# Second expert mixture: DVE copies its lanes' gate and up weights in two pieces a step, in place of four

## The chip, the cores and the metric

The kernel runs on one core of one Trainium2 chip. The metric is the device time of one execution in microseconds (us). Several executions are timed, and one more is taken with the hardware profiler; everything that is said of engines, queues and instructions comes from that one. PE is TensorE (its weight loads are listed as PEld), DVE is VectorE, ACT is ScalarE, POOL is GpSimd and SP is SyncE. The letter q behind an engine's name (PEldq) marks an instruction of that engine's sequencer: reading a register from memory, a branch, register arithmetic.

## What is computed

1024 tokens of width 1024, all in float32, go through two transformer blocks. Each block ends with a mixture of experts, and the change is in the second one. Cut to what matters, with `K` 8, 64 experts of hidden width 256:

```python
def moe_ffn(h, w_router, router_bias, w_gate, w_up, w_down, ...):
    scores = jax.nn.sigmoid((xt @ w_router).astype(jnp.float32))
    ...                                    # 8 of 64 experts for each of 1024 tokens
    def block_ffn(args):                   # a block of tokens that share an expert
        xb, e = args
        return (jax.nn.silu(xb @ w_gate[e]) * (xb @ w_up[e])) @ w_down[e]

    yb = lax.map(block_ffn, (xin, blk_e)).reshape(NB * MOE_BLOCK, D)
    y_assign = yb[dest] * sw[:, None].astype(yb.dtype)
    routed = jax.ops.segment_sum(y_assign, stok, num_segments=T)
    shared = (jax.nn.silu(xt @ ws_gate) * (xt @ ws_up)) @ ws_down
    return (routed + shared).reshape(B, S, D)
```

## The kernel before

Both mixtures use the function `experts`. A block is 128 token rows. In the second mixture it is cut into four lanes of 32 rows (`L` = 4), and each lane may belong to another expert. The routing of these inputs gives 72 blocks. The first mixture has two lanes (`L` = 2).

The weights of an expert are 1 MB each for gate, up and down. SP loads them, expert after expert, into four slots (`w_gu`, `w_dn`); a slot is loaded again as soon as the last block that needs it has been computed. PE can read the slot of lane 0 where it lies. The weights of the other three lanes are copied each step into fixed places (`st_gu`, `st_dn`): ACT copies those of lane 1, DVE those of lanes 2 and 3. The gate and up weights of a lane are 4096 elements a partition, and the copy is cut along the contraction index `c`, which has 8 values. `PIECES` says into how many pieces DVE cuts it (line 1830); ACT always uses two. In the trace DVE's two destinations carry the names `h` and `more`, ACT's has the name `second`.

One step `i` of the loop does this on each engine, in this order:

- PE (`step`, line 1987): the gate and up matmuls of block `i` into `gu_ps` (lines 1998 and 2003). Ahead of the first matmul of each piece it waits until DVE has made the copies of that piece (`g_staged`, line 1995), and ahead of the first and the fifth `c` for ACT's. Then the down matmuls of block `i`-1 (`finish`, lines 2029 and 2034), and then the transposes of block `i`'s hidden rows (`turn_hidden`, line 2014), which wait for `hid`.
- DVE (`step`, line 2146): it waits until the gate and up matmuls of block `i` are done, copies the first piece of block `i`+1 for both lanes (line 2135), then multiplies `hid` of block `i` out of ACT's silu and PSUM (line 2153), copies the other pieces, then the down weights of both lanes of block `i` (line 2143, 2048 elements a partition each), and last transposes the gathered token rows of block `i`+2 (line 2124), for which it waits until they have landed.
- ACT: the silu of block `i` (line 2088), two copies for lane 1 (line 2054), `hid_t` out of PSUM (line 2092), the shares (line 2071), the scaled output rows (line 2080), the down weights of lane 1 (line 2062).
- POOL: it gathers the token rows of a block with four indirect DMAs (line 1466), and adds a block's output rows to the sums in memory with another (line 1942). Of these adds one must have landed ahead of the next: `mark_y` (line 1941) waits for that.

The two lines that set DVE's order are:

```python
                stage_gate_up(es, (0,))                   # line 2151, ahead of hid
                stage_gate_up(es, range(1, PIECES))       # line 2157, behind hid
```

The loop body holds four steps; at every fourth step each engine goes through the loop's branch again. Below, a step is called a loop-end step when PE passes that branch between its transposes and the next gate and up matmuls (`i` = 2, 6, 10, ..., 70), and an ordinary step otherwise.

Of the kernel before, what the change touches and what calls it, by code (L numbers as in the profile page):

```python
# [1796 lines left out]
def experts(nc, G, E, NB, W, rows_d, out_d, loaded, stage, work, by_slot=False, more=None, spent=None, then=()):  # L1797
# [6 lines left out]
    with ph.ctx:  # L1804
# [3 lines left out]
        L = 2 if more is None else 4  # L1808
# [18 lines left out]
            st_dn = {1: work[:, 4:6], 2: stage[:, 4:6], 3: work[:, 6:8]}  # L1827
        y_last = st_dn[1][:, 0, :]
        XT = len(x_t)
        PIECES = L  # L1830
        ON_ACT = 1 if L == 4 else 0
        on_dve = range(1 + ON_ACT, L)
        N_DVE = len(on_dve)
# [83 lines left out]
        def _(pool):  # L1917
# [58 lines left out]
            if not by_slot:  # L1976
                pool.wait_ge(x_ready, n + XT)
                pool.wait_ge(share_ready, n + 1)
                pool.wait_ge(g_staged, n * (PIECES * N_DVE) + PIECES * N_DVE)
                pool.wait_ge(d_staged, n * N_DVE)  # L1980
# [5 lines left out]
        def _(pe):  # L1986
            def step(i, turn, rounds):
# [5 lines left out]
                for c in range(C):  # L1993
                    if c % (C // PIECES) == 0:
                        pe.wait_ge(g_staged, i * (PIECES * N_DVE) + (c * PIECES // C + 1) * N_DVE)
                    if ON_ACT and c % (C // 2) == 0:
# [123 lines left out]
        def _(v):  # L2120
            d = nc.vector

            def turn_x(slot):
                d.transpose(x_t[slot % XT].rearrange("p c (a j) -> p a c j", j=QUARTER),  # L2124
                            xb[:, slot, :, 0:SUB].rearrange("p a (i c) -> p a c i", c=C)).then_inc(x_ready, 1)
# [4 lines left out]
            def stage_gate_up(es, pieces):  # L2130
                slots = [e % W for e in es]
                for h in pieces:
                    cs = slice(h * (C // PIECES), (h + 1) * (C // PIECES))
                    for a, ws in zip(on_dve, slots):
                        d.tensor_copy(st_gu[a][:, :, cs, :], w_gu[:, bass.ds(ws, 1), :, cs, :].rearrange(  # L2135
                            "p o g c n -> p (o g) c n")).then_inc(g_staged, 1)

            def stage_down(b):
                es = experts_of(b)
                v.wait_ge(d_ready, es[-1] + 1)  # L2140
                v.wait_ge(y_ready, b + 1)
                for a, e in zip(on_dve, es):
                    d.tensor_copy(st_dn[a].rearrange("p c n -> p (c n)"),
                                  w_dn[:, bass.ds(e % W, 1)].rearrange("p o c n -> p (o c n)")).then_inc(d_staged, 1)

            def step(i, turn, rounds):
# [7 lines left out]
                if XT == 1:  # L2154
                    v.wait_ge(x_in[1 - slot], (i + 1) // 2 * 64 + 64 if isinstance(i, int) else rounds * 4 + 128)
                    turn_x(1 - slot)
                stage_gate_up(es, range(1, PIECES))
                stage_down(i)
# [6 lines left out]
            v.wait_ge(g_ready, es[-1] + 1)  # L2165
            stage_gate_up(es, range(PIECES))
            for b in range(XT):
# [733 lines left out]
def program(nc, A, out):  # L2901
# [10 lines left out]
    with ExitStack() as ctx:  # L2912
# [18 lines left out]
        with ExitStack() as moe:  # L2931
            moe_state(nc, moe, G, K1, E1, NB1, SUB, 2)
            expert_state(nc, G, W1, A["w_gate"], A["w_up"], A["w_down"])
            logits = moe.enter_context(nc.sbuf_tensor("logits_1", [P, T, GROUPS1 + E1], F32))
            with nc.sbuf_tensor("yb", [P, C, S], F32) as yb:
                G.yb = yb
                G.x2 = second[:]
                G.gate_in = [nc.alloc_semaphore(f"gate_in{i}") for i in range(2)]
                with nc.sbuf_tensor("w_gate", [P, 2, C, D // 4], F32) as w_gate:
                    attention(nc, A, G, qk_d, v_d, mask_d, w_gate)  # L2940
                    merge(nc, A, G, rows1_d, logits[:], w_gate)

            G.w_gu = moe.enter_context(nc.sbuf_tensor("w_gu_1", [P, W1, 2, C, F_EXP], F32))
            G.w_dn = moe.enter_context(nc.sbuf_tensor("w_dn_1", [P, W1, FC, D], F32))
            G.h, G.u = second, first
            route1(nc, A, G, logits[:])
            dispatch(nc, G, K1, E1, NB1, rows1_d)
            with nc.sbuf_tensor("work_1", [P, 1, D], F32) as work:
                experts(nc, G, E1, NB1, W1, rows1_d, y1_d, W1, first[:], work[:], by_slot=True)

        with ExitStack() as moe:
# [37 lines left out]
            with nc.sbuf_tensor("more_2", [P, 5, D], F32) as more:  # L2989
                experts(nc, G, E2, NB2, W2, rows2_d, sum_d, W_EARLY, first[:], second[:], more=more[:],  # L2990
                        spent=spent[:].rearrange("p i n -> p (i n)"), then=[
                        (ln[:, 0], A["ln2_g_2"]), (ln[:, 1], A["ln2_b_2"])])
# [16 lines left out]
```

## Time and profile before

| | |
|---|---|
| median of 3 runs | 3310.26 us (3305.33 to 3311.96) |
| the profiled execution, time | 3302.2 us |
| the profiled execution, span from the first to the last instruction | 3299.9 us |
| PE busy over the span | 2963.0 us (90%) |
| DVE busy over the span | 1822.8 us (55%) |
| ACT, POOL busy over the span | 1202.7 us (36%), 824.5 us (25%) |
| mean granted TensorE clock | 0.952 of full speed |

A busy share is a mean over stages that have different limits; the second mixture takes the stretch from about 2400 us to 3240 us, and DVE is far busier in it than over the whole span. Matmuls of PE overlap: in the stage a group of four (one for each lane) starts every 0.43 us, though each is listed with 0.59 us. In the list of instructions in order of time a bracket behind a row tells how long the engine was idle ahead of it, and which event ended that as the profile infers it: the last update, in that idle time, of any semaphore that the instruction waits for.

### The profile page before, as it was taken

The page shows a single profiled execution, that of the slowest core. Times are in us where ns is not written, and L with a number is a line of the kernel's source. Part 1 is how long each engine was busy: PE and PEld are TensorE (multiplying, and loading weights), DVE is VectorE, ACT ScalarE, POOL GpSimd, SP SyncE. Part 2 cuts the span into 40 slices and gives each one's busy share as a digit, 9 for nine tenths or more (in the row PEclk, how much of TensorE's full clock was granted, in tenths as well). Part 3 has the DMA queues.
Part 4 walks back from the last instruction along what each step waited for, and adds up shares of the span by engine and source line. Part 5 has one row for each costly group of instructions (what it writes and reads, how often), then busy time and mean ns, then how long its engine had stood idle before and what let it go on. Part 6 is the DMA issues. An engine that isn't in the chain of part 4 may idle for free. (4 is left out here: it accounts for less than half of the span.)

```text
span 3299.9 us, 53016 instructions
## 1 busy us (share of the span) xinstructions
PE 2963.0 (90%) x17159; PEld 1407.0 (43%) x17160; DVE 1822.8 (55%) x2799; ACT 1202.7 (36%) x1768; POOL 824.5 (25%) x918
## 2 busy tenths in 40 slices
PE   8999989996999999498959999898889999999992
PEld 4444445553666445232326777344423322222230
DVE  3221234445777312444435777334478887888885
ACT  2222133333545100111113333021157766666774
POOL 1100000000000000144541000000058766767772
PEclk9999999997999999699978999898989999999996
DMA  6221021114122220589952000213179999999996
GB/s 242 85 107 44 0 90 51 51 50 101 52 63 67 71 72 32 221 355 417 416 216 90 26 25 29 89 49 109 67 293 317 340 377 379 316 356 350 342 303 198
DMA packets 188557, 565.56 MB, mean 171 GB/s; under 512 B 25468, under 2 KB 103904, under 8 KB 151296
## 3 DMA queue, kind: packets, MB, share of 16 engines
q1 hardware_dynamic: 146576, 425.10, 34.0%
q0 software_dynamic: 36912, 126.39, 13.2%
q10 hardware_dynamic: 4968, 12.74, 1.0%
q8 instruction: 62, 1.02, 0.1%
q14 instruction: 39, 0.32, 0.0%
HBM read 463.30 MB, written 100.86 MB: 171 GB/s over the span
## 5 line engine op out<-in xcount | busy, mean ns | idle before, releaser
L1561 POOL COPY moe_idx<-moe_slot_idx 128x4 int32<-128x4 int32 x4 | 0.6, 188 | 1804.3 <-DVE moe_slot_idx L1739 1804.3
L1466 POOL DMA_INDIRECT moe_xb<-token_rows,moe_idx x408 | 421.5, 1033 | 108.9 <-issue 95.0
L2135 DVE COPY h<-w_gu 128x1024 f32 (+1 forms) x342 | 266.2, 779 | 235.6 <-PE gu_ps L2003 153.7
L2029 PE MATMUL y_ps<-w_dn,hid_t 128*32 (+1 forms) x768 | 347.1, 595 | 11.4 <-ACT second L2062 7.6
L2034 PE MATMUL y_ps<-h,hid_t 128*32 128x512 f32 (+1 forms) x768 | 347.2, 595 | 0.0
L362 PE MATMUL front<-second,wcol 128*128 128x512 f32 x768 | 330.4, 592 | 4.9 <-ACTq L68 2.5
L2054 ACT ACTIVATE second<-w_gu 128x2048 f32 x146 | 271.3, 1906 | 72.8 <-issue 38.0
L1998 PE MATMUL gu_ps<-w_gu,more 128*32 x576 | 258.6, 603 | 27.3 <-DVE more L2124 15.2
L1998 PE MATMUL gu_ps<-w_gu,scores_mask 128*32 x576 | 256.7, 599 | 14.7 <-DVE h L2135 11.1
L2034 PE MATMUL y_ps<-second,hid_t 128*32 128x512 f32 x1152 | 261.8, 596 | 0.0
L2003 PE MATMUL gu_ps<-second,more 128*32 128x512 f32 x576 | 258.7, 603 | 0.0
L2003 PE MATMUL gu_ps<-h,more 128*32 128x512 f32 x576 | 258.7, 603 | 0.0
L2003 PE MATMUL gu_ps<-more 128*32 128x512 f32 x576 | 258.7, 603 | 0.0
L2003 PE MATMUL gu_ps<-second,scores_mask 128*32 128x512 f32 x576 | 256.9, 599 | 0.0
L2003 PE MATMUL gu_ps<-more,scores_mask 128*32 128x512 f32 x576 | 256.9, 599 | 0.0
L2003 PE MATMUL gu_ps<-h,scores_mask 128*32 128x512 f32 x576 | 256.9, 599 | 0.0
L362 PEld LDWEIGHTS front<-second,wcol 128*128 128x128 f32 x768 | 145.8, 190 | 188.6 <-issue 188.6
L1998 PE MATMUL gu_ps<-w_gu,work 128*64 x384 | 181.0, 627 | 34.4 <-DVE work L2124 31.7
L2135 DVE COPY more<-w_gu 128x1024 f32 x292 | 204.3, 700 | 0.0
L2029 PEld LDWEIGHTS y_ps<-w_dn,hid_t 128*32 128x32 f32 (+1 forms) x768 | 89.4, 117 | 238.0 <-issue 238.0
L2003 PE MATMUL gu_ps<-h,work 128*64 128x512 f32 x384 | 181.1, 627 | 0.0
L1942 POOL DMA_INDIRECT token_sums<-h,idx_y x71 | 169.1, 2381 | 15.0 <-issue 13.2
(494 smaller groups left out, 6143.6 us busy)
## 6 DMA issues: line engine op xcount, KB each, us to landing
w_gu<-in_w_gate_dram SPq DMA_DIRECT2D x96, 1024.0 KB, 11.6
w_gu<-in_w_up_dram SPq DMA_DIRECT2D x96, 1024.0 KB, 14.1
w_dn<-in_w_down_dram SPq DMA_DIRECT2D x96, 1024.0 KB, 15.1
wcol<-in_w_in_dram SPq DMA_DIRECT2D x12, 1024.0 KB, 5.1
qk_by_head<-stage SPq DMA_DIRECT2D x32, 384.0 KB, 4.4
qk<-qk_by_head SPq DMA_DIRECT2D x16, 768.0 KB
expert_rows<-h ACTq DMA_DIRECT2D x24, 512.0 KB, 2.7
w_gu<-in_w_in_dram SPq DMA_DIRECT2D x20, 512.0 KB, 4.2
```

The costliest lines, as they stand in the source:

```text
L362: last = nc.tensor.matmul(ps[:, slot, c, h * BANK:(h + 1) * BANK], wcol[:, k, kc, c * P:(c + 1) * P], G.u[:, kc, h * BANK:(h + 1) * BANK], ...
L1466: g.indirect_dma_start(G.xb[:, slot, a, :], None, pieces, bass.IndirectOffsetOnAxis(ap=G.idx[:, slot, a:a + 1], axis=0)).then_inc(G.xb_in[ ...
L1561: g.tensor_copy(G.idx[:, b, :], G.slot_idx[:, b, :]).then_inc(idx_ready, 1)
L1942: g.indirect_dma_start(out_d, bass.IndirectOffsetOnAxis(ap=idx_y[:, slot:slot + 1], axis=0), y[:, slot, :], None, compute_op=ALU.add).then ...
L1998: nc.tensor.matmul(gu_ps[0:SIZE, slot], x_t[slot % XT][:, c, 0:SIZE], w_gu[:, bass.ds(ws, 1), :, c, :].rearrange("p o g n -> p (o g) n"), ...
L2003: last = nc.tensor.matmul(gu_ps[at, slot], x_t[slot % XT][:, c, at], st_gu[a][:, :, c, :], start=c == 0, stop=c == C - 1)
L2029: nc.tensor.matmul(y_ps[0:SIZE, cs], hid_t[:, c, 0:SIZE], w_dn[:, bass.ds(ws, 1), c, cs].rearrange("p o n -> p (o n)"), start=c == 0, stop ...
L2034: last = nc.tensor.matmul(y_ps[at, cs], hid_t[:, c, at], st_dn[a][:, c, cs], start=c == 0, stop=c == FC - 1)
L2054: s.activation(st_gu[1][:, :, cs, :], w_gu[:, bass.ds(ws, 1), :, cs, :].rearrange("p o g c n -> p (o g) c n"), ACT.Copy).then_inc(act_g_st ...
L2135: d.tensor_copy(st_gu[a][:, :, cs, :], w_gu[:, bass.ds(ws, 1), :, cs, :].rearrange("p o g c n -> p (o g) c n")).then_inc(g_staged, 1)
```

## The change

```diff
@@ -1827,7 +1827,7 @@
         y_last = st_dn[1][:, 0, :]
         XT = len(x_t)
-        PIECES = L
+        PIECES = 2
         ON_ACT = 1 if L == 4 else 0
         on_dve = range(1 + ON_ACT, L)
         N_DVE = len(on_dve)
```

In the first mixture `L` is 2, so `PIECES` stays 2 there and nothing changes. In the second it goes from 4 to 2. All that uses `PIECES` follows: `stage_gate_up` of DVE copies four values of `c` at a time (2048 elements a partition, as two runs of 1024) in place of two, so each step has four such copies in place of eight, two ahead of `hid` and two behind it; PE waits for `g_staged` at `c` = 0 and 4 in place of 0, 2, 4 and 6; the counts of `g_staged` are halved everywhere. What is copied, from where and to where, stays the same.

## Rows read from the trace of the kernel before

**Rows 1.** The page's first line.
```profile
span 3299.9 us, 53016 instructions
```

**Rows 2.** Stretches cut at ends of gate/up groups: length, busy by engine, clock, DMA.
```profile
core 0: us, PE busy (x) PEld busy (x) DVE busy (x) ACT busy (x) POOL busy (x), PEclk, DMA share, GB/s
2412.85:2446.01 33.16, 30.69 (x267) 9.28 (x270) 27.77 (x36) 22.89 (x29) 18.22 (x19) 0.95 0.57 196
2446.01:2504.23 58.22, 54.70 (x494) 17.20 (x490) 49.61 (x61) 39.89 (x50) 43.34 (x45) 1.00 1.03 373
2504.23:2646.97 142.74, 142.11 (x1278) 43.72 (x1274) 125.95 (x155) 104.01 (x130) 109.97 (x117) 1.00 0.95 322
2646.97:2850.50 203.53, 188.12 (x1670) 58.82 (x1666) 166.43 (x205) 135.84 (x170) 138.41 (x155) 0.99 1.01 367
2850.50:2989.20 138.70, 133.85 (x1181) 40.52 (x1176) 116.60 (x144) 96.24 (x120) 99.89 (x109) 0.98 0.98 343
2989.20:3103.32 114.12, 109.21 (x986) 33.89 (x980) 99.71 (x121) 79.76 (x100) 88.19 (x91) 1.00 0.96 330
3103.32:3149.60 46.28, 43.70 (x397) 13.67 (x392) 38.55 (x49) 31.86 (x40) 33.88 (x37) 1.00 1.03 376
3149.60:3226.01 76.41, 76.35 (x690) 23.79 (x686) 69.28 (x85) 55.75 (x70) 61.34 (x64) 1.00 0.86 267
```

**Rows 3.** DVE in order of time: start, length, line, operation, idle time before.
```profile
2436.66 0.40 DVE L2153 TENSOR_TENSOR hid<-act_g,gu_ps 128x256 f32<-128x256 f32 x1
...
2448.44 0.41 DVE L2153 TENSOR_TENSOR hid<-act_g,gu_ps 128x256 f32<-128x256 f32 x1
...
2625.22 0.69 DVE L2135 COPY h<-w_gu 128x1024 f32 x1 [0.72 <-PE gu_ps L2003]
2625.83 0.68 DVE L2135 COPY more<-w_gu 128x1024 f32 x1
2626.43 0.41 DVE L2153 TENSOR_TENSOR hid<-act_g,gu_ps 128x256 f32<-128x256 f32 x1
...
2630.51 1.21 DVE L2143 COPY h<-w_dn 128x2048 f32 x1
2631.64 1.22 DVE L2143 COPY second<-w_dn 128x2048 f32 x1
...
2736.43 1.21 DVE L2143 COPY h<-w_dn 128x2048 f32 x1
...
3184.37 0.40 DVE L2153 TENSOR_TENSOR hid<-act_g,gu_ps 128x256 f32<-128x256 f32 x1
...
3216.52 0.41 DVE L2153 TENSOR_TENSOR hid<-act_g,gu_ps 128x256 f32<-128x256 f32 x1
```

**Rows 4.** PE in order of time: first gate/up matmul of a step, and a transpose.
```profile
2438.93 0.62 PE L1998 MATMUL gu_ps<-w_gu,scores_mask 128*32 x1
...
2450.34 0.61 PE L1998 MATMUL gu_ps<-w_gu,more 128*32 x1 [0.46 <-DVE more L2135]
...
2628.34 0.51 PE L2014 MATMUL h_ps<-ident,hid 128*128 128x128 f32 x2
2628.77 0.62 PE L1998 MATMUL gu_ps<-w_gu,more 128*32 x1
...
3186.25 0.61 PE L1998 MATMUL gu_ps<-w_gu,more 128*32 x1
...
3218.94 0.61 PE L1998 MATMUL gu_ps<-w_gu,scores_mask 128*32 x1
```

**Rows 5.** Line 1989 from 2440 to 3220 us: duration least/median/most, ns.
```profile
L1989 PEldq TENSOR_LOAD <-moe_blk_e x68: 297/304/323, 2449.1 to 3217.7; - x68
```

**Rows 6.** Waits from 2440 to 3220 us: total us, times, longest.
```profile
POOL mark_y L1941 <- DMA token_sums<-h,idx_y: 84.7, 50, 3.4
DVE more L2124 <- DMA moe_xb<-token_rows,moe_idx: 42.9, 28, 2.9
DVE scores_mask L2124 <- DMA moe_xb<-token_rows,moe_idx: 34.0, 21, 2.9
```

**Rows 7.** POOL in order of time.
```profile
2724.41 0.43 POOL L1941 TENSOR_TENSOR mark_y<-tok 128x1 f32<-128x1 f32 x1 [2.92 <-DMA token_sums<-h,idx_y]
...
2736.45 1.25 POOL L1941 TENSOR_TENSOR mark_y<-tok 128x1 f32<-128x1 f32 x1 [2.31 <-DMA token_sums<-h,idx_y]
```

## The prediction, made before the changed kernel was run

> **What bounds the kernel now.** The change touches only the loop of the second mixture, so I cut that stretch into parts and looked at each part's DMA share and length per step first [rows 2]. The eight parts hold 71 steps (3, 5, 13, 17, 12, 10, 4 and 7) and 813.16 us, 11.45 us a step. They are of two kinds. In the third and the last the DMA share is 0.95 and 0.86, PE is busy all the time, and a step takes 142.74/13 = 10.98 and 76.41/7 = 10.92 us: **PE sets the pace.** In the second, the fourth and the seventh the DMA share is 1.01 to 1.03, and a step takes 11.6, 12.0 and 11.6 us: DVE waits 49 times, 77 us in all, until gathered rows have landed, and POOL waits 50 times, 85 us, until the last add to the sums has landed [rows 6]; **the transfers set the pace.** The fifth and the sixth are mixtures. Over the 71 steps 36 take 11.05 us or less, by the distance between the ends of their gate and up groups.
>
> Next I read one quiet step in order of time, on DVE and PE side by side. The gate and up matmuls of the block end near 2624.97; DVE, idle until then, copies the first piece from 2625.22 to about 2626.5 and ends `hid` at 2626.43 + 0.41 = 2626.84 [rows 3]. PE is then in the down matmuls of the block before; the transposes that need `hid` start at 2628.34, and the next gate and up matmuls at 2628.77 [rows 4]. At first sight `hid` is 1.50 us early. That is not its slack.
>
> The distance from the end of `hid` to the first gate and up matmul shows why. In the quiet step it is 1.93 us. In 27 of the 52 ordinary steps behind the first step, those in which `hid` comes late, it lies between 1.46 and 1.54 us, and in none below: 2448.85 to 2450.34 is 1.49 in the first, 3184.77 to 3186.25 is 1.48 in the last. In the 18 loop-end steps it lies between 1.87 and 2.05 us: 2437.06 to 2438.93 in the first, 3216.93 to 3218.94 in the last, and 17 of them are at 1.95 or more, also where `hid` comes early [rows 3, 4]. So PE needs a fixed time from `hid` to its next gate and up group. It is sequencer work: the weight load of the transposes is the instruction that waits for `hid`, and behind it in PE's queue stand the read of the next expert's number (0.30 us by itself, [rows 5]), the register arithmetic on it, and in a loop-end step the branch. None of it starts ahead of that wait. **The slack of `hid` is therefore about 0.45 us in an ordinary quiet step (1.93 less 1.48) and nothing in a loop-end step.**
>
> **The change, part by part.** *Copies behind `hid`.* A pair of 1024-element copies starts 0.61 us apart, a pair of 2048-element copies 1.13 us apart [rows 3]. Eight of the small ones are 4.86 us a step, four of the large ones 4.52: DVE gains 0.34 us a step behind the same data. Where DVE waits for PE or for gathered rows at the end of its step, this buys nothing, and no part of rows 2 has DVE at its limit. Ahead of the first block eight copies lie on the path with nothing beside them, so 0.3 us comes off once.
>
> The Trainium skill, "VectorE: DVE Perf Modes", section "The TRN2 errata — SBUF-src ops pay a fixed extra latency per instruction", says that such an operation pays a fixed cost per instruction and that larger tiles spread it. The two distances agree: twice the elements cost 1.13 us and not 1.22. By that rule alone the sum would be a gain; it is the third rival below.
>
> *`hid`.* Ahead of it now stand two copies of 1.13 us in place of two of 0.61: `hid` ends 2 x (1.13 - 0.61) = 1.04 us later after the start of the first copy. ACT's silu, the other input, is done long before. Of the 1.04 us an ordinary quiet step hides 0.45 and shows 0.57 to 0.59; a loop-end step hides nothing. With 10.87 us for a quiet ordinary step and 10.94 for a loop-end one (read in order of time), PE's floor becomes 11.43 and 11.97 us, 11.57 on average. That is above what 36 steps take now, and below what the steps in the DMA-bound parts take.
>
> *The waits of PE.* It waits at `c` = 0 and 4. In a quiet step the second piece is ready 2.26 + 0.33 + 2.26 = 4.85 us after the first copy's start; the gate and up group would start about 4.1 us after it, and reaches `c` = 4 another 3.4 us on (8 groups of four, 0.43 us each). It is 2.7 us early; if `hid` is late, the group starts late with it, so the cover holds.
>
> *The sum.* I let every step take the longer of its present time and PE's new floor. By the parts of rows 2, in order: +1.7, +0.1, +7.5, +1.5, +6.0, +3.8, +0.5, +4.7, together +25.8. The first step has no down matmuls to hide behind and loses 1.0 more; the 0.3 us ahead of the loop comes off: **+26.5 us**.
>
> *POOL.* `mark_y` stands between the landing of one add and the start of the next. It takes 0.43 us while DVE makes 1024-element copies, and 1.25 us in the one shown that starts right behind the start of a 2048-element copy (2736.43) [rows 3, 7]. After the change nearly all copies beside it are of the long kind. From both sides: nothing, if the landing gets earlier by as much as the queue empties, or 0.5 us in each of the 26 steps of the DMA-bound parts, 13 us. I take half, **+6.5 us**, since the two rows show the delay but not that it reaches the end.
>
> The Trainium skill, "SBUF — State Buffer", section "SBUF: two separate sides", says that a VectorE copy of this kind and a GpSimd operation hold a shared pair of ports by turns, each for its whole instruction. Rows 7 agree for one operation; what a longer hold does to POOL's indirect DMAs no row here shows.
>
> The profiled execution takes 3302.2 us (span 3299.9 [rows 1]), 8.1 us below the median of the three runs, 3310.26. I add the 33 us to the median: 3310.3 + 33 = **3343 us**. Something like 0.2%, 6.6 us, is what a measurement of this kernel can tell from no change.
>
> **The rivals.** *1. Lateness is kept* (chance 0.13). The sum lets PE's longer steps absorb late rows and late weights. If these come later in step with PE, because loads and gathers are issued on its signals, then every step shows its whole shift: 27 ordinary steps with late `hid` x 1.04, 18 loop-end steps x 1.0, 26 others x 0.58, 61 us: 3371. For it: SP issues the loads on PE's signals. Against: with a DMA share of 1.03 the queue is full whenever they are issued. I expect about 45 us, 3355, if it decides.
>
> *2. Lateness is absorbed over whole parts* (0.12). If a part takes the longer of its present total and its floor, single long steps vanish: +1.7, 0, +7.5, 0, +0.1, +1.8, 0, +4.7, 16 us: 3326. With the full 1.50 us that the transposes seem to leave as slack, only late steps would lose, and DMA would take most of that: about 3313; I give this last form 0.06 by itself.
>
> *3. DVE sets the pace, and the change is a gain* (0.05). If the end of DVE's row transposes decided each step, 0.34 us x 71 = 24 us would come off: 3286. It decides if DVE reaches those transposes behind the landing of the rows. Rows 6 speak against it in 49 steps, and in the quiet steps DVE is idle ahead of its first copy (0.72 us in rows 3).
>
> *4. PE's first group waits for the second piece* (0.06). The profile names DVE's copy of the second piece as what ended the idle time before a late group [rows 4]. If that were real, the group would start 0.25 us behind the second of two pieces, at 5.3 us after the end of the last group and not 4.36: a step of 12.4, 71 x 12.4 - 813 = 67 us: 3377. Against it: in loop-end steps the same copies end at the same distance and the group starts half a microsecond later.
>
> That the change doesn't do what it says is no rival: one constant sets copies and counts alike.
>
> **How the numbers follow.** The forecast has 0.58, the rivals 0.13, 0.12 + 0.06, 0.05 and 0.06. The forecast's own range goes from 3334 (+25.8 and a low reading) to 3352 (POOL's 13 us and a high reading). For 8 in 10 it reaches down to rival 2's 3326 less 4 for the spread of the runs, and up to rival 1 with POOL's cost, 3362: 3322 to 3362. Rival 3 gives faster 0.05; the last form of rival 2 gives the same, 0.07 with its edges; slower has 0.88.
>
> **What would show it.** Right: `hid` ends about 2.65 us after the first copy's start (1.62 now); the first gate and up group 1.46 to 1.54 us behind it in nearly all ordinary steps, 2.0 in loop-end ones; steps of 11.43 and 11.97 in the third and last part, a few per cent idle PE there; the second, fourth and seventh part about as long as before; `mark_y` near 1 us. Wrong: quiet steps still at 10.87 (the slack was 1.5 us), groups that start later than 2.1 us behind `hid` (another wait took over), or longer DMA-bound parts (lateness was kept). Also a granted clock below 0.97 in parts that had 1.00: PE idles more, and the clock's cost is in no term here.

## The result, and the profile after

The changed kernel takes 3328.96 us, the median of three runs (3328.94 to 3329.94), against 3310.26 (3305.33 to 3311.96): ratio 1.0061 [1.0041, 1.0081], 18.7 us slower. A repeat with five runs against nine, the last experiment below, gives 1.0072 [1.0058, 1.0085], 24.5 us. The two profiled executions differ by 26.9 us, 3326.8 against 3299.9 [rows 1]:

```profile
span 3326.8 us, 52294 instructions
```

The same eight stretches of the loop, cut at the ends of the same gate and up groups as [rows 2] (length, busy time of PE, PEld, DVE, ACT and POOL with counts, granted clock, DMA share, GB/s):

```profile
2410.91:2447.85 36.94, 32.08 (x269) 9.67 (x270) 27.78 (x24) 22.89 (x29) 19.01 (x20) 0.91 0.54 188
2447.85:2505.84 57.99, 54.70 (x494) 17.23 (x490) 46.63 (x40) 39.89 (x50) 47.07 (x45) 1.00 1.03 371
2505.84:2656.78 150.94, 142.25 (x1279) 44.80 (x1274) 121.07 (x104) 103.56 (x130) 126.17 (x118) 1.00 0.91 310
2656.78:2858.89 202.11, 186.27 (x1671) 58.62 (x1666) 157.61 (x136) 135.60 (x170) 152.69 (x153) 1.00 1.00 364
2858.89:3008.78 149.89, 136.07 (x1180) 41.93 (x1176) 111.76 (x96) 96.05 (x120) 108.45 (x110) 0.97 0.94 324
3008.78:3125.25 116.47, 109.42 (x984) 34.43 (x980) 93.13 (x80) 79.65 (x100) 96.94 (x91) 1.00 0.94 318
3125.25:3171.78 46.53, 43.77 (x396) 13.79 (x392) 37.33 (x32) 31.87 (x40) 37.96 (x36) 1.00 1.03 370
3171.78:3253.20 81.42, 76.60 (x690) 24.12 (x686) 65.04 (x56) 55.74 (x70) 67.57 (x64) 1.00 0.81 251
```

Against [rows 2] the parts change by +3.8, -0.2, +8.2, -1.4, +11.2, +2.4, +0.3 and +5.0, together +29.1 us. In the third and the last PE was busy all the time; now it idles 8.7 and 4.8 us, and a step takes 150.94/13 = 11.61 and 81.42/7 = 11.63 us. The parts with a DMA share above 1 kept their length.

A quiet step and the loop-end step behind it, on DVE in order of time (start, length, line, operation, idle time before):

```profile
2610.54 1.23 DVE L2135 COPY h<-w_gu 128x2048 f32 x1 [1.22 <-PE gu_ps L2003]
2611.68 1.22 DVE L2135 COPY more<-w_gu 128x2048 f32 x1
2612.82 0.41 DVE L2153 TENSOR_TENSOR hid<-act_g,gu_ps 128x256 f32<-128x256 f32 x1
2613.15 1.22 DVE L2135 COPY h<-w_gu 128x2048 f32 x1
2614.29 1.22 DVE L2135 COPY more<-w_gu 128x2048 f32 x1
...
2622.04 1.23 DVE L2135 COPY h<-w_gu 128x2048 f32 x1 [1.48 <-PE gu_ps L2003]
...
2624.32 0.41 DVE L2153 TENSOR_TENSOR hid<-act_g,gu_ps 128x256 f32<-128x256 f32 x1
```

The transposes and the first gate and up matmul of the same two steps, on PE:

```profile
2613.67 0.51 PE L2014 MATMUL h_ps<-ident,hid 128*128 128x128 f32 x2
2614.73 0.61 PE L1998 MATMUL gu_ps<-w_gu,more 128*32 x1 [0.55 <-DVE h L2135]
...
2626.74 0.61 PE L1998 MATMUL gu_ps<-w_gu,scores_mask 128*32 x1 [1.06 <-ACT second L2054]
```

`hid` ends 2613.23 - 2610.54 = 2.69 us behind the start of the first copy (1.62 in [rows 3]). The first gate and up matmul starts 2614.73 - 2613.23 = 1.50 us behind `hid`, in the loop-end step 2626.74 - 2624.73 = 2.01. Over the 68 steps behind the first three the two distances are 1.46 to 1.55 and 1.97 to 2.02 us; quiet steps take 11.46 to 11.54 and 12.0 us. The group starts 0.78 us ahead of the end of the second piece (2614.29 + 1.22 = 2615.51), so it does not wait for it: rival 4 falls. DVE is idle for 1.22 and 1.48 us ahead of its first copy, so its 0.34 us a step buy nothing: rival 3 falls.

POOL's operations from 2440 to 3220 us, by line (count, busy us, mean ns, idle time before and its releasers), first in the kernel before:

```profile
L1466 POOL DMA_INDIRECT moe_xb<-token_rows,moe_idx x272 | 290.1, 1067 | 72.5 <-issue 63.0 <-DMA token_sums<-h,idx_y 0.3
L1942 POOL DMA_INDIRECT token_sums<-h,idx_y x69 | 165.5, 2398 | 14.6 <-issue 13.0 <-ACT share L2071 1.3
...
L1941 POOL TENSOR_TENSOR mark_y<-tok 128x1 f32<-128x1 f32 x68 | 33.8, 497 | 86.9 <-DMA token_sums<-h,idx_y 84.7 <-POOL idx_y L1937 1.4
```

and in the changed one:

```profile
L1466 POOL DMA_INDIRECT moe_xb<-token_rows,moe_idx x264 | 331.8, 1257 | 71.3 <-issue 63.0
L1942 POOL DMA_INDIRECT token_sums<-h,idx_y x66 | 189.5, 2872 | 14.4 <-issue 13.9 <-ACT share L2071 0.2
L1941 POOL TENSOR_TENSOR mark_y<-tok 128x1 f32<-128x1 f32 x66 | 44.0, 666 | 49.6 <-DMA token_sums<-h,idx_y 47.3 <-POOL idx_y L1937 1.4
```

Not `mark_y` alone, but POOL's gathers and adds too became longer; of 292 gathers around the loop 59 take over 1.8 us, before none. What POOL loses there it no longer waits for landings: 84.7 us [rows 6] became 47.3. What decides is the DVE copy that an operation lies beside. Of the changed kernel's gathers in this stretch the 167 with no DVE copy beside them take 0.94 to 1.04 us, as such gathers do in every kernel of this document; the 68 that lie for more than half of their time beside copies of 2048 take 2.07 us on average.

### The profile page after: what moved, and what is told of

Same layout as the page of the kernel before. It is cut to its first block and busy times, and to the rows that moved or that the text cites. A ratio compares the mean times of both kernels' runs of the same rounds, so it can differ in the third digit from the quotient of the medians.

```text
span 3326.8 us, 52294 instructions
## 1 busy us (share of the span) xinstructions
PE 2965.7 (89%) x17159; PEld 1411.2 (42%) x17160; DVE 1788.4 (54%) x2507; ACT 1201.8 (36%) x1768; POOL 887.2 (27%) x918
## 3 DMA queue, kind: packets, MB, share of 16 engines
q10 hardware_dynamic: 4968, 12.74, 1.0%
## 5 line engine op out<-in xcount | busy, mean ns | idle before, releaser
L1466 POOL DMA_INDIRECT moe_xb<-token_rows,moe_idx x408 | 474.4, 1163 | 109.9 <-issue 97.0
L2135 DVE COPY h<-w_gu 128x2048 f32 x196 | 239.2, 1221 | 305.6 <-PE gu_ps L2003 226.6
L1942 POOL DMA_INDIRECT token_sums<-h,idx_y x71 | 203.8, 2870 | 15.7 <-issue 15.1
L2135 DVE COPY more<-w_gu 128x2048 f32 x146 | 178.0, 1219 | 0.0
```

The lines of the kernel that those rows point to most:

```text
L1466: g.indirect_dma_start(G.xb[:, slot, a, :], None, pieces, bass.IndirectOffsetOnAxis(ap=G.idx[:, slot, a:a + 1], axis=0)).then_inc(G.xb_in[ ...
L1942: g.indirect_dma_start(out_d, bass.IndirectOffsetOnAxis(ap=idx_y[:, slot:slot + 1], axis=0), y[:, slot, :], None, compute_op=ALU.add).then ...
```

## The experiments

Each ratio is against the kernel before, run on the same chip beside it; an edit named "before" or "changed" starts from that kernel.

**A later `hid` with short copies.** Before, with two of the four pieces ahead of `hid`:

```diff
-                stage_gate_up(es, (0,))
+                stage_gate_up(es, range(2) if L == 4 else (0,))
...
-                stage_gate_up(es, range(1, PIECES))
+                stage_gate_up(es, range(2 if L == 4 else 1, PIECES))
```

> Four pieces of 1024 elements as in the kernel before, but hid behind the second piece. Theory: hid ends 4 x 0.61 + 0.40 = 2.84 us behind the first copy's start (2.68 with the change), the group starts at 4.6 us behind the last group's end, 5.1 in loop-end steps; steps of 11.6 and 12.2 us, about 0.15 x 71 = 11 us slower than the change: 3335 to 3348. Rival (the longer copies cost): all copies are short, so the time is that of the kernel before, 3303 to 3317.

Measured: 3345.73 us (3343.58 to 3346.32), 1.012 [1.0104, 1.0135]. Four copies of 1024 stand ahead of `hid`, which ends 3.2 us after the group ahead of it (2.93 in the changed kernel); the distance from `hid` to the next group is again 1.46 to 1.53 and 2.0 us, and the third part takes 154.61 us. No gather takes over 1.8 us. DVE waits for gathered rows for only 2.9 us in all. So a late `hid` alone, with every copy as long as before, gives a loss of this kind.

**The way from `hid` to the group.** The transposes of a step stand at the end of PE's step, ahead of the branch and the read of the next expert's number. The edit puts them behind both:

```diff
                 e = pe.value_load(G.blk_e[0:1, 0, bass.ds(i, 1)], min_val=0, max_val=E - 1)
+                if L == 4 and not (isinstance(i, int) and i == 0):
+                    turn_hidden(i)
...
-                turn_hidden(i + 1)
+                if L != 4:
+                    turn_hidden(i + 1)
...
+            if L == 4:
+                turn_hidden(n)
```

On the changed kernel:

> The change, with one more edit on PE: the transposes of the hidden rows stand at the head of the next step, behind the loop's branch and the read of the expert's number, in place of at the end of the step before. Theory: branch and read no longer lie behind hid, only the register arithmetic of the group's addresses does; the gap from hid to the group falls from 1.5 and 2.0 us to about 0.8 in both kinds of step, hid at 2.92 us is then early enough, and quiet steps are 10.87 to 10.95 us with two pieces: 3298 to 3313, some 20 us below the change. Rival (the copies' length, or a wait for the pieces, sets the group's start): the time stays at 3329.

and on the kernel before:

> The kernel before with that same edit on PE. Theory: quiet steps stay at 10.87 us, since hid was hidden there; in the 27 steps with late hid and in loop-end steps the group starts up to 0.7 and 1.2 us earlier, at most 27 us in all, of which the DMA-bound parts give back most: 3290 to 3308. Rival (late groups wait for the second piece, not for PE's own way): late steps stay as they are, 3305 to 3312.

Measured: 3346.44 us (3341.18 to 3350.13), 1.0118 [1.0102, 1.0133], and 3307.99 (3305.42 to 3319.57), 1.0009 [1.0, 1.0018]. The first is a miss by more than 30 us; the second lies at the upper edge of its theory's range and inside its rival's, whose condition failed: late groups did not stay as they were. A late step of the first on DVE (columns as above):

```profile
2606.35 2.08 DVE L2129 STREAM_TRANSPOSE scores_mask<-moe_xb 128x1024 f32<-128x1024 f32 x1 [5.09 <-DMA moe_xb<-token_rows,moe_idx]
...
2610.71 0.41 DVE L2158 TENSOR_TENSOR hid<-act_g,gu_ps 128x256 f32<-128x256 f32 x1
```

and of the same step on PE:

```profile
2611.18 0.50 PE L2017 MATMUL h_ps<-ident,hid 128*128 128x128 f32 x2 [2.92 <-DVE hid L2158]
2611.72 0.61 PE L2000 MATMUL gu_ps<-w_gu,scores_mask 128*32 x1
```

The mechanism is shown: 2611.72 - 2611.12 = 0.60 us behind `hid`, in place of 1.50 (0.59 to 0.69 in the late steps of both kernels), and the steps in which nothing is late are back at 10.87 us. But every second or third step waits for gathered rows instead, here 5.09 us. POOL ahead of them, in order of time:

```profile
2592.81 1.02 POOL L1466 DMA_INDIRECT moe_xb<-token_rows,moe_idx  x1
2594.14 2.36 POOL L1466 DMA_INDIRECT moe_xb<-token_rows,moe_idx  x1 [0.30 <-issue]
2596.80 2.30 POOL L1466 DMA_INDIRECT moe_xb<-token_rows,moe_idx  x1 [0.30 <-issue]
2599.41 1.97 POOL L1466 DMA_INDIRECT moe_xb<-token_rows,moe_idx  x1 [0.30 <-issue]
2601.38 0.20 POOL L1937 COPY idx_y<-moe_slot_row 128x1 int32 x1
2601.74 0.19 POOL L1941 TENSOR_TENSOR mark_y<-tok 128x1 f32<-128x1 f32 x1 [0.16 <-POOL idx_y L1937]
2602.41 1.65 POOL L1942 DMA_INDIRECT token_sums<-h,idx_y  x1 [0.48 <-issue]
```

and DVE's copies beside them:

```profile
2594.02 1.23 DVE L2140 COPY h<-w_gu 128x2048 f32 x1 [1.35 <-PE gu_ps L2005]
2595.16 1.22 DVE L2140 COPY more<-w_gu 128x2048 f32 x1
...
2597.76 1.22 DVE L2140 COPY more<-w_gu 128x2048 f32 x1
...
2600.05 1.21 DVE L2148 COPY second<-w_dn 128x2048 f32 x1
```

The profile names no landing and no signal of another engine that POOL waits for, only its own issues; the four gathers take 7.65 us, against 4 x 1.07 on average before. The first has no copy beside it. The other three end at 2596.50, 2599.10 and 2601.38, each 0.12 us behind the end of a DVE copy (2596.38, 2598.98 and 2601.26). Of 292 gathers 76 take over 1.8 us, with the same edit and short copies 3. **The length of the pieces alone, between these two kernels, is 38 us.** It is a second cost, which the changed kernel hides.

The kernel before has another reason to gain nothing from this edit. Two adds of its fourth part, where I had read the pace of the transfers from the DMA share (the second `mark_y` of [rows 7] stands between them):

```profile
2724.99 2.76 POOL L1942 DMA_INDIRECT token_sums<-h,idx_y  x1 [0.15 <-issue]
...
2737.85 2.46 POOL L1942 DMA_INDIRECT token_sums<-h,idx_y  x1 [0.15 <-issue]
```

In that part an add starts every 11.80 us on average, and a step takes 11.97; `mark_y` starts 11.04 us behind the start of the add ahead of it and has waited for that add to land 16 times of 17. With the early transposes an add starts every 11.84 us. The pace is that of a chain, add, landing, `mark_y`, next add, and PE's way is not in it.

**Long copies with an early `hid`, by two ways.** The changed kernel with the first piece cut at `c` = 2 (copies of 1024 and 3072):

```diff
-        PIECES = 2
+        CUTS = (0, 2, 8) if L == 4 else (0, 4, 8)
+        PIECES = len(CUTS) - 1
...
```

> Two pieces, but cut at c = 2: a pair of 1024-element copies ahead of hid as in the kernel before, a pair of 3072-element copies behind it. Theory (the later hid on PE's fixed way to its next group): hid ends 1.62 us behind the first copy's start, quiet steps are back at 10.87 us, the gap from hid to the group stays 1.46 to 1.54 us (2.0 in loop-end steps). Behind a late hid the group may wait some 0.1 us at c = 2. Time within 0.2% of the kernel before, 3303 to 3317. Rival (the longer copies themselves cost, by what they do to POOL: its gathers went from 1067 to 1257 ns and its adds from 2398 to 2887 ns with the change): these copies are longer still, so the time is at or above that of the change, 3329 or more.

Measured: 3346.66 us (3344.79 to 3348.22), 1.0124 [1.0108, 1.0139]: the rival's outcome. `hid` is back at 1.86 us in quiet steps, and these take 10.87 us, but DVE waits 114.6 us for gathered rows, up to 5.2 us at a time, and steps of 13 to 15 us stand between them.

The changed kernel with `hid` ahead of both pieces:

```diff
-                stage_gate_up(es, (0,))
+                if L != 4:
+                    stage_gate_up(es, (0,))
                 v.wait_ge(silu_done, i + 1)
                 d.tensor_tensor(hid[:], act_g[:], gu_ps[:, slot, 1, :], ALU.mult).then_inc(hid_ready, 1)
+                if L == 4:
+                    stage_gate_up(es, (0,))
```

> The change, with hid ahead of both pieces in place of between them; nothing is changed on PE. hid is then earlier than in the kernel before. Theory of two limits (the late hid sets the changed kernel's steps, and behind it POOL, held up by the longer copies, needs some 11.6 to 12 us a step): quiet steps reach 10.87 us again but gathered rows then come late, POOL hardly waits, and the time is that of the other kernels with long copies and a timely hid, 3335 to 3352. Rival (the late hid is all there is): 3298 to 3312.

Measured: 3324.94 us (3323.44 to 3332.28), 1.0063 [1.005, 1.0076], between the two expectations. `hid` is no longer late, yet the loop takes 831.4 us against 813.16: DVE waits 109.7 us for gathered rows (76.9 in [rows 6]), and POOL waits for landings in only 26.4. In the steps with late rows the group now waits for the first piece, which has moved behind `hid`: it starts 2.57 to 2.68 us behind `hid` there. Undoing the cause that I had predicted brings next to nothing, 1.0063 against 1.0061 and 1.0072, and not 19 to 25 us, since the second cause stands right behind it.

**Relief for POOL.** The copies of the down weights are 2048 long in both kernels. Cut in halves of 1024 (DN is 2 in the second mixture; the counts that PE and POOL wait for are doubled), on the kernel before:

```diff
...
-                    d.tensor_copy(st_dn[a].rearrange("p c n -> p (c n)"),
-                                  w_dn[:, bass.ds(e % W, 1)].rearrange("p o c n -> p (o c n)")).then_inc(d_staged, 1)
+                    for k in range(DN):
+                        cs = slice(k * FC // DN, (k + 1) * FC // DN)
+                        d.tensor_copy(st_dn[a][:, cs].rearrange("p c n -> p (c n)"),
+                                      w_dn[:, bass.ds(e % W, 1), cs].rearrange("p o c n -> p (o c n)")).then_inc(d_staged, 1)
```

> The kernel before, with DVE's copies of the down weights cut into halves of 1024 elements, so that DVE makes no long copy at all (DVE pays 2 x 0.08 us a step). Theory: POOL's copy of the gather indices, which lies beside these copies, falls from 0.94 to some 0.5 us, POOL has half a microsecond more a step, and the parts in which rows come late get shorter: 3295 to 3306. Rival (the length of a copy doesn't matter to POOL's share of the time): no change, 3303 to 3312.

on the changed one:

> The change, with the down copies cut into halves of 1024 elements. Theory: in the changed kernel the late hid sets nearly all steps (11.43 and 11.97 us) and POOL's cost is covered there, so relief of POOL gives little: 3322 to 3330. Rival (POOL sets the changed kernel's steps too): 10 us or more below the change, under 3320.

and on the changed one with early transposes:

> Two long pieces and early transposes on PE, which gave 3346, with the down copies cut into halves. Theory (there POOL, held up by long copies, sets the steps): relief of POOL shows in full, 10 to 25 us: 3321 to 3336, where the same edit gave the changed kernel 4 us. Rival (something else in the early transposes costs): 3340 or more.

Measured, in this order: 3292.99 us (3290.79 to 3295.15), 0.9956 [0.9943, 0.9968]; 3324.71 (3323.21 to 3325.81), 1.0052 [1.0039, 1.0065]; 3314.22 (3312.98 to 3317.03), 1.0027 [1.0018, 1.0037]. POOL's adds in the first of them, by line:

```profile
L1943 POOL DMA_INDIRECT token_sums<-h,idx_y x69 | 133.0, 1927 | 14.3 <-issue 14.0
```

and DVE's waits for rows in the same run (total us, times, longest):

```profile
DVE more L2125 <- DMA moe_xb<-token_rows,moe_idx: 24.7, 21, 2.4
DVE scores_mask L2125 <- DMA moe_xb<-token_rows,moe_idx: 24.2, 20, 2.3
```

The adds went from 2398 to 1927 ns, the waits for rows from 76.9 to 48.9 us, and the fourth part from 203.53 to 195.38, with an add every 11.50 us there in place of 11.80. The copy of the gather indices, which my theory went by, fell to 770 ns only. One edit, three values: 15 us on the kernel before, 4 to 8 on the changed one (against its first runs and the repeat), whose third and last part stay at 150.94 and 81.41 us, and 32 on the changed one without PE's fixed way, more than I expected. The changed kernel is paced by PE and feels POOL in little more than its fourth part (202.11 to 197.83 us); with PE's way out, what relieves POOL shows.

**Shorter pieces.** Early transposes and eight pieces of 512, on the kernel before:

```diff
-        PIECES = L
+        PIECES = 8 if L == 4 else L
```

> The kernel before with the early transposes on PE and eight pieces of 512 elements in place of four of 1024. With 2048 elements this arrangement took 3346, with 1024 it took 3308. Theory (POOL waits for the end of the copy at hand): POOL's busy time per step falls below the 9.2 us it had with four pieces, rows are late less often, DVE pays 8 x 0.08 = 0.6 us a step out of its reserve: 3285 to 3306. Rival (only copies over a certain length hurt, or DVE's own time becomes the limit): 3308 or more.

Measured: 3336.52 us (3324.71 to 3347.37), 1.0093 [1.0073, 1.0114], a miss. In the profiled execution, the one of 3324.71, quiet steps take 10.87 us, but the fourth part takes 216.51. DVE is busy for 174.78 us of it, so its own time alone is not the bound. On POOL and DVE, in order of time:

```profile
2718.13 3.40 POOL L1941 TENSOR_TENSOR mark_y<-tok 128x1 f32<-128x1 f32 x1 [2.91 <-DMA token_sums<-h,idx_y]
2720.26 1.22 DVE L2148 COPY second<-w_dn 128x2048 f32 x1
2721.68 1.65 POOL L1942 DMA_INDIRECT token_sums<-h,idx_y  x1 [0.15 <-issue]
...
2732.03 2.13 POOL L1941 TENSOR_TENSOR mark_y<-tok 128x1 f32<-128x1 f32 x1 [2.84 <-DMA token_sums<-h,idx_y]
2732.89 1.22 DVE L2148 COPY second<-w_dn 128x2048 f32 x1
2734.31 1.65 POOL L1942 DMA_INDIRECT token_sums<-h,idx_y  x1 [0.15 <-issue]
```

The first `mark_y` is held while DVE makes copies of 512 and then the two down copies without a pause, the second one beside the down copies alone; both end 0.05 us behind the last of them. Over the loop `mark_y` takes more than 1.3 us 13 times, up to 4.35 us, and each time it ends 0.04 to 0.06 us behind the last of such a row of copies. In the fourth part it takes 1.84 us on average (0.56 in the kernel before), an add starts every 12.54 us in place of 11.80, and a step takes 12.74 in place of 11.97: the chain of adds has become longer. So short copies in a row can hold a POOL operation as well as a long one. Why they let the gathers and adds through and held `mark_y` stays open.

**Both limits eased, short copies.** Before, with early transposes and halved down copies:

> The kernel before, with the early transposes on PE (which alone gave 3308) and with the down copies cut into halves (which alone gave 3293). Theory: each step has two limits, PE's way behind hid and POOL with its late rows; the early transposes alone bought nothing because POOL was next, so with POOL relieved they do buy something, up to 0.7 us in the steps with late hid: 3280 to 3291. Rival (rows that are late because of the DMA queue, whatever POOL and PE do): 3291 to 3298, as with the halves alone.

and before, with `hid` ahead of all four pieces (the edit shown above, with short copies) and halved down copies, PE as it was:

> The kernel before, with hid ahead of all four pieces and the down copies cut into halves; PE as in the kernel before. hid is 0.9 us earlier in a quiet step, and behind late rows the group starts some 1.9 us after DVE gets going in place of 3.1. Theory: as for the run with early transposes, 3280 to 3291. Rival (late rows are the DMA queue's): 3291 to 3298.

Measured: 3291.14 us (3287.16 to 3297.0), 0.9952 [0.994, 0.9963], and **3279.75 us (3279.32 to 3286.46), 0.992 [0.9907, 0.9933]**, 25 us below the kernel before and 49 below the changed one: the best version found. The first is the rival's outcome: with the halves alone the ratio was 0.9956, so the early transposes add nothing to them. The second came out slightly below its theory. Its third and fourth part in the profiled execution, its slowest (columns as above):

```profile
2503.09:2644.67 141.58, 141.46 (x1279) 43.58 (x1274) 131.40 (x182) 103.59 (x130) 106.38 (x117) 1.00 0.95 325
2644.67:2839.52 194.85, 185.75 (x1671) 57.90 (x1666) 171.74 (x239) 135.83 (x170) 137.66 (x155) 1.00 1.03 375
```

PE is busy for 141.46 of 141.58 us in the one: that part is at PE's bound. In the other an add starts every 11.44 us, and a step takes 11.46: it goes by the chain of adds. `hid` and the halves were not separated there. The loops of the two profiled executions take 800.4 and 795.6 us; gate and up groups at a lower clock, explained below, cost 5.6 us in the first and nothing in the second, more than the difference. Whether the order on DVE avoids them, or chance did, no run shows.

**The changed kernel again**, unedited, in five runs:

> The changed kernel once more, beside more runs of the kernel before on one chip. The kernel before spreads over 10 us, the changed one over 1 us in its first three runs. Theory (with the late hid, PE's regular steps set the time and the queue's chances are covered): the changed kernel keeps its small spread, 3327 to 3331, and lies 20 to 25 us above the median of many runs of the kernel before, 1.006 to 1.0075. Rival (the three runs of before were typical, median 3310): 1.0055 or less.

Measured: 3332.4 us (3328.66 to 3333.01), the kernel before 3307.87 (3304.82 to 3311.61, nine runs), 1.0072 [1.0058, 1.0085]. The ratio is as expected; the time lies 1.4 us above its range, and the spread is 4 us and not 1.

## Why the prediction was right on the side, and 14 us too high

**`hid` and PE's fixed way: held.** `hid` is 1.07 us later behind the first copy (1.04 forecast); the way to the next group stayed at 1.46 to 1.55 and 2.0 us; PE's floor is 11.46 to 11.54 and 12.00 us (11.43 and 11.97 forecast). That the way is made of what stands in PE's queue behind the waiting weight load was read from distances then; with the branch and the read moved ahead, both at once, it is 0.60 us, so it is shown now.

**The sum by parts: held as a sum, in part by luck.** Forecast +26.5 with the first step and the copies ahead of the loop, measured +29.1 in the loop and +26.9 in the span. For the loop alone the forecast was 26.8; the span agrees better only since the first group of the changed kernel ended 1.9 us earlier, where 0.3 was forecast. The third, seventh and last part came within 0.7 us. The second, the fourth and the sixth took 0.3, 2.9 and 1.4 us less than forecast, as in rival 2, which does not hold for the whole: it gave the fifth part 0.1 us, and its quiet steps show their shift there one by one. The fifth took 11.2 in place of 6.0. Of these 5.2 us 2.2 are a cost that the prediction had named but put into no term, the clock. Another 1.5 are one step whose rows came late (DVE waits 3.09 us for them) and were in time before, and 1.0 is a step with late weights that shows the whole shift of `hid`, as in rival 1. The clock also explains the 1.1 us by which the first part exceeds the forecast (its first group has a mean granted clock of 0.74, before 0.85, and takes 9.49 us in place of 8.29) and 1.7 of the 2.9 us that the fourth took less (the kernel before has a slow group there, the changed one none). Two gate and up groups of the fifth part, in windows cut at their first and last matmul, behind a quiet one:

```profile
2614.73:2621.80 7.07, 7.07 (x68) 2.32 (x72) 5.17 (x4) 4.12 (x8) 6.22 (x6) 1.00 1.03 406
2876.78:2885.55 8.77, 8.77 (x68) 2.69 (x72) 5.02 (x4) 3.60 (x6) 7.55 (x8) 0.81 0.55 115
...
2905.61:2915.60 9.99, 9.99 (x68) 2.61 (x72) 5.02 (x4) 3.62 (x6) 6.16 (x9) 0.70 1.02 379
```

A group takes 7.07 us at 2.4 GHz throughout. The second started 5.87 us behind the group ahead of it, after PE had done nothing but transposes for 2.6 us, at a mean granted clock of 0.81, part of it at 1.2 GHz: 1.70 us more. The third did so after its weights came late, as in the kernel before too: 2.92 us more. The kernel before had such groups too: their extra time, over all steps, is 5.3 us there and 7.0 in the changed kernel.

**POOL's term failed.** The step is "I take half, +6.5 us". `mark_y` went from 497 to 666 ns on average, not near 1 us, and none of it reached an end: the DMA-paced parts changed by -0.2, -1.4 and +0.3 us. The waits for landings fell by 37 us, which is the case that I had given for the lower bound, nothing. I had looked at the one operation that a row showed and not at the gathers and adds, which lost 190 and 474 ns each. The mechanism of the term is real, as the run with eight pieces shows, where `mark_y` took 1.84 us and the chain of adds grew with it; its size was taken from one row. Without this term the sum is the +26.5 that the profiles show as +26.9.

**The base was high.** The parts were summed on an execution of 3302.2 us and added to 3310.26: these 8.1 us and POOL's 6.5 are the 14. 3310.26 is the median of three runs; the other four medians of the kernel before lie at 3304.8, 3306.05, 3307.87 and 3308.26 us. 18.7 us in the first comparison and 24.5 in the repeat are one effect of some 22 us, inside the intervals of both. Rival 1, which gave 45 to 61 us, falls. The result lies below the forecast's own 3334 to 3352, inside the wide range, and nearer to rival 2's 3326 than to 3343; that it is not rival 2 is read from the parts, not from the time.

The Trainium skill, "SBUF — State Buffer", section "SBUF: two separate sides", says that a DMA issued from POOL's queue has its descriptors written by that engine, which is locked out while VectorE makes an fp32 copy within SBUF. The runs agree: gathers over 1.8 us occur 47 to 76 times of 292 in the six kernels with copies of 2048 or 3072 for gate and up, and none to three times in the six with copies of 1024 there. The first six have 372 of them, and 371 end 0.116 to 0.126 us behind the end of a DVE copy; of the changed kernel's gathers of up to 1.05 us none ends sooner than 1.4 us behind one. That a DVE copy holds them until it ends is shown; that it is the descriptors that wait, no row names.

## What to carry to other kernels

The slack of an operation ends not where the engine that needs it is busy with other work, but at that engine's next group, less all that stands in its queue behind the wait: measure that distance in the steps where the operation is late. Ahead of making an engine's instructions longer, look at how long every operation of the other engines takes beside its long and its short ones. Where two limits lie close together, undoing one shows little: undo each alone, and both. And a DMA share above 1 doesn't say that the transfers are at their limit: the fourth part had 1.01, and 8 us came off when the copies beside its chain of adds were halved.

## What the runs showed of the hardware that was not expected

- POOL's indirect DMA instructions depend on the DVE copies beside them: gathers of 1067 ns on average before, 1257 in the changed kernel and 1370 ns with early transposes besides; adds of 2398 and 2872 ns, and 1927 with halved down copies. The length of the copies alone does not fix it, where the operation falls does too: with two short pieces ahead of `hid`, and down copies of 2048 as before, the adds take 1803 ns, as 63 of 65 lie mostly beside copies of 1024.
- A POOL operation can be held by a row of short copies too: `mark_y` by up to 4.35 us beside copies of 512 and the down copies behind them.
- The start of DVE's next copy lies 1.13 us behind that of one of 2048 elements and 0.61 behind one of 1024, so a cut costs some 0.08 us. The Trainium skill, "VectorE: DVE Perf Modes", section "The TRN2 errata — SBUF-src ops pay a fixed extra latency per instruction", gives the fixed cost as a reason for large operands; the distances agree, but here the cut pays: halving the down copies made the kernel 15 us faster.
- Late rows and weights can cost more than their lateness, by the clock: in the changed kernel with early transposes the extra time of slow gate and up groups came to 16.4 us, with the first piece cut at 2 to some 14 us in eight groups, with `hid` ahead of four pieces and halved down copies to nothing. Why the gathers come late in some steps and not in others stays open.
